# Four column sums of an attention output, interleaved with a half unit of gate products

### Which function is being tuned?

```python
o_a = gdn_chunked(q_a, k_a, v_a, g_log, beta)
o_a = rmsnorm(o_a, gdn_norm_g) * silu(gate_a)          # root mean square over each head's 128 values
y_a = einsum("bse,ed->bsd", o_a, w_o_gdn)
...
merged = sigmoid(gate_br_a) * y_a + sigmoid(gate_br_b) * y_b
x = x + einsum("bsd,de->bse", merged, w_out)
```

### What was edited?

The list of products from the sums on becomes oan 0, oan 1, gates (7, 0), oan 2, oan 3, gates (7, 1), o_gdn. The first projection no longer waits for all four results at once: it waits for the next one ahead of every second of its eight slices. ScalarE copies each half of gates 7 after the pair of roots ahead of it.

```diff
@@ TensorE
                 b = new("oan", hp)
                 pe.wait_ge(bank_free("oan", hp), used("oan", hp) - 1)
                 mm(b[:, :], ones, sq[:, hp * 512:(hp + 1) * 512], start=True, stop=True).then_inc(product_ready, 1)
-            half_unit(("gates", 7), "w_gates", hT, 0)
-            half_unit(("gates", 7), "w_gates", hT, 1)
-            pe.wait_ge(S("oa_done"), nth("oa_done", 4))
+                if hp % 2 == 1:
+                    half_unit(("gates", 7), "w_gates", hT, hp // 2)
+
+            def each_normed(k):
+                if k % 2 == 0:
+                    pe.wait_ge(S("oa_done"), nth("oa_done"))
+
             for i in range(4):
-                to_features(("o_gdn", i), "w_o_gdn", oaT)
+                to_features(("o_gdn", i), "w_o_gdn", oaT, fresh=each_normed if i == 0 else None)
@@ ScalarE
                 A_(rs[:, hp % 2, :], rs[:, hp % 2, :], ACT.Exp, scale=-0.5).then_inc(S("oa_root"), 1)
-            half_kept(7, 0)
-            half_kept(7, 1)
+                if hp % 2 == 1:
+                    half_kept(7, hp // 2)
```

### What did one profiled run look like?

One profiled execution on the slowest core, in us unless ns is written; L12 is line 12 of the kernel. 1 busy time (PEld: TensorE's weight loads), 2 busy tenths in 40 slices (PEclk: granted clock), 3 DMA queues, 4 the chain that ended last, 5 costly groups with the idle time before them and its releaser, 6 DMA issues.

```text
span 1495.2 us, 23622 instructions
## 1 busy us (share of the span) xinstructions
PE 1442.9 (97%) x9902; PEld 1159.2 (78%) x9902; DVE 528.5 (35%) x1277; ACT 322.5 (22%) x699; POOL 9.0 (1%) x76
## 2 busy tenths in 40 slices
PE   8999999999999999999999999999999988998878
PEld 6868889978888888888888888888666655655554
DVE  2536164221434330328853542014333322322222
ACT  1143311331100000121546531102111111111111
POOL 0000000000000000000000000000000000000000
PEclk9999999999999999999999999999999999999999
DMA  8343424223434324644334443376999999999997
GB/s 336 134 165 128 188 92 155 86 85 143 167 141 157 135 78 155 236 141 170 113 114 139 144 167 116 138 327 265 387 426 424 424 425 425 425 425 425 425 424 293
DMA packets 60296, 349.14 MB, mean 234 GB/s; under 512 B 12728, under 2 KB 13848, under 8 KB 21024
## 3 DMA queue, kind: packets, MB, share of 16 engines
q1 hardware_dynamic: 56880, 339.13, 57.7%
q10 hardware_dynamic: 2960, 6.40, 1.3%
q0 software_dynamic: 352, 2.11, 0.4%
HBM read 415.31 MB, written 1.51 MB: 279 GB/s over the span
## 4 chain that ended last, share of the span: by engine, by line
PE 93%; DMA 3%; issue 2%; SPq 1%; DVE 1%; ACT 0%; DVEq 0%; ACTq 0%
PE bank L396 38%; PE bank L1101 10%; PE bank L447 9%; PE bank L410 6%; PE bank L1133 5%; PE bank L1122 5%; PE bank L1145 5%; PE bank L463 3%; DMA work<-w_up_e_dram 2%; PE bank L572 1%; PE bank L528 1%; PE bank L958 1%; DMA ring<-w_down_e_dram 1%; PE bank L479 1%; PE bank L581 1%
## 5 line engine op out<-in xcount | busy, mean ns | idle before, releaser
L396 PE MATMUL bank<-hT,ring 128*128 128x256 f32 x1920 | 421.2, 380 | 0.2
L396 PEld LDWEIGHTS bank<-hT,ring 128*128 128x128 f32 x1920 | 362.6, 190 | 53.5 <-issue 5.4
L1789 DVE TENSOR_TENSOR xT<-xT,bank 128x512 f32<-128x512 f32 (+1 forms) x103 | 69.2, 672 | 288.4 <-PE bank L1122 180.1
L396 PE MATMUL bank<-work,ring 128*128 128x256 f32 x704 | 153.6, 379 | 0.0
L396 PEld LDWEIGHTS bank<-work,ring 128*128 128x128 f32 x704 | 133.5, 190 | 18.9 <-issue 1.0
L447 PE MATMUL bank<-work,ring 128*128 128x256 f32 x608 | 131.6, 379 | 0.0
L1101 PE MATMUL bank<-work 128*32 128x256 f32 x1296 | 119.8, 387 | 11.0 <-issue 11.0
L447 PEld LDWEIGHTS bank<-work,ring 128*128 128x128 f32 x608 | 115.5, 190 | 15.7
L1101 PEld LDWEIGHTS bank<-work 128*32 128x32 f32 x1296 | 62.3, 112 | 35.4 <-issue 17.5
L1122 PEld LDWEIGHTS bank<-selw,work 128*128 128x128 f32 x352 | 63.3, 189 | 34.0 <-issue 27.1
L1101 PE MATMUL bank<-ring,work 128*32 128x256 f32 x656 | 80.1, 380 | 8.6 <-issue 8.6
(11 more groups left out here) (375 smaller groups left out, 1637.8 us busy)
## 6 DMA issues: line engine op xcount, KB each, us to landing
work<-w_gate_e_dram SPq DMA_DIRECT2D x43, 1024.0 KB, 26.7
work<-w_up_e_dram SPq DMA_DIRECT2D x38, 1024.0 KB, 26.3
ring<-w_down_e_dram SPq DMA_DIRECT2D x25, 1024.0 KB, 27.0
work<-w_down_e_dram SPq DMA_DIRECT2D x25, 1024.0 KB, 26.3
ring<-w_up_dram SPq DMA_DIRECT2D x22, 1024.0 KB, 4.8
ring<-w_gate_e_dram SPq DMA_DIRECT2D x21, 1024.0 KB, 25.6
ring<-w_gates_dram SPq DMA_DIRECT2D x20, 1024.0 KB, 5.0
ring<-w_up_e_dram SPq DMA_DIRECT2D x16, 1024.0 KB, 27.1
```

Of the source, the lines that this page charges most:

```text
L396: m = mm(b[:, j * SEQ:(j + 1) * SEQ], w[:, k, j * P:(j + 1) * P], tile(k), start=(k == 0), stop=(k == kt - 1))
L1789: return v.tensor_tensor(dst, a, b, ALU.add)
```

### What were the times without the change?

| what | before |
|---|---|
| median of three runs | 1495.25 us (1494.5 to 1495.59) |
| the profiled execution, its own time | 1496.88 us |
| its span in the trace | 1495.2 us |
| TensorE matmul busy | 1442.9 us (97%) |
| TensorE weight load busy | 1159.2 us (78%) |
| VectorE busy | 528.5 us (35%) |
| ScalarE busy | 322.5 us (22%) |
| mean granted TensorE clock | 0.995 of full speed |
| TensorE's share of the chain of waits | 93% |
| L814 (the sums) | 322.7 to 329.5 us |
| L463 (gates 7) | 329.5 to 337.2 us |

### What was predicted before the run?

TensorE was taken to set the end, with bank waits deciding. The projection 2.6 us later plus about 1.1 us of clock made some 3.7 us at the end: 1499.0 us, range 1497.4 to 1500.7; slower had chance 0.72.

### Did it help?

The kernel needs nearly the same time, 0.37% more.

The changed kernel takes 1501.18 us (median of seven runs, 1500.39 to 1501.63), the kernel before beside it 1495.64 us (1494.5 to 1496.16). The ratio is 1.0037, with a 95% interval of 1.0028 to 1.0046: slower by 5.5 us. The direction was as forecast; the time lies 0.5 us above the range that was given.

What follows compares the result with a forecast made beforehand.

Steps and rivals of the forecast that it cites:

- the banks decide, and which product waits for which: Around the sums: renumbered, gates (7, 0) waits for oa 0, sum 2 for oa 1, sum 3 for oa 2, gates (7, 1) for oa 3.
- the chain from sum to next product takes 3.4 us: After sums 2 and 3: 1.13 to Ln, 1.39 to the multiply, 0.75 for it, 0.14 to TensorE, 3.4 us in all.
- the waits by pair give nothing: At the first projection: all four results are long done by its start, so waiting by pair gains nothing.
- a hole of 1.53 us stays: On TensorE at the sums: the existing hole of 1.53 us remains after the change.
- With longer holes I add about 1.1 us: Clock on TensorE from the sums to the projection: longer holes cost about 1.1 us beyond the waits.
- 2.6 us later: Start of the projection, at full clock: about 340.0 against 337.4 before, 2.6 us later.
- The sum itself: From 326.10 at full clock: gates (7, 0) ends at 329.6, sum 3 starts 333.0, gates (7, 1) 336.5, projection about 340.0.
- the half clock in sum 3 cost 0.9 us in the kernel before: Sum 3 of the kernel before: granted clock of 0.50 made it 1.97 against 1.10, about 0.9 us.
- the strongest way to no loss: Half unit in the middle keeps the clock full, later waits absorb part: 1497.0 us; within 0.2% had chance 0.24.

### Why the direction was right and the size was not

The main cause: the banks are handed out in the order of the products, and the new order put sum 3 on the bank of the third attention output and the second half of gates 7 on that of the fourth. Each of these banks is read only with the root that the sum just made, so TensorE stood still twice (2.32 and 2.23 us) for Ln, Exp and multiply. With the same order and the same waits for the projection, but other banks, the kernel took 1493.92 us instead of 1501.18; with the order of before and only the banks changed it took 1503.93. The half clock (1.2 of 2.4 GHz) that came with these holes is 2.5 of the 5.5 us lost: with ten matmuls in the holes, whose results nobody reads, the kernel took 1498.69 us.

The six traces can be laid on one scale. All kernels do the same work up to the first sum, so the column counts from the first sum's start to the projection's start, as the timelines show them:

| kernel | first sum | projection | between | against the pair waits alone | timed median, against theirs (1495.11) |
|---|---|---|---|---|---|
| before, its profiled execution | 322.69 | 337.22 | 14.53 | +0.72 | +0.44 |
| order of before, waits by pair alone | 321.57 | 335.38 | 13.81 | 0 | 0 |
| changed kernel | 322.27 | 341.61 | 19.34 | +5.53 | +6.07 |
| changed kernel, late holes filled | 321.23 | 338.32 | 17.09 | +3.28 | +3.58 |
| changed kernel, other banks | 322.67 | 334.78 | 12.11 | -1.70 | -1.19 |
| order of before, changed banks | 321.86 | 344.43 | 22.57 | +8.76 | +8.82 |

From the projection to the end of the span all six take 1157.7 to 1158.0 us, so what is lost between arrives at the end in full. Each row rests on one trace.

- That the banks decide, and which product waits for which: right. The holes stand where the renumbering puts them, each ended by VectorE's read.
- That the chain from sum to next product takes 3.4 us: right. From sum 2 (329.20) to sum 3 (332.54) it took 3.34, from sum 3 to the gates, with the clock falling, 3.46.
- That the waits by pair give nothing: right. They alone took 1495.11 us against 1495.55 (0.9987 to 1.0006).
- That a hole of 1.53 us stays: right, 1.53 us; it moved ahead of the first half unit.
- "With longer holes I add about 1.1 us" for the clock: this term failed. Against the same kernel with its late holes filled, the half clock behind them cost 19.34 - 17.09 = 2.25 us by the traces and 1501.18 - 1498.69 = 2.49 us by the times, nearly all of it in one half unit (5.78 against 3.72 us). The prediction had read 0.9 and 0.8 us of half clock in the kernel before, where the clock was down for about 3.4 us, and gave the longer holes 1.1 without working it out; after the change it was down for about 6.8 us, from 333.4 to 340.2.
- "2.6 us later" by the waits alone: too small, because a sum at full clock was set against a baseline that was not. The sum itself was right: it put the projection 340.0 - 322.69 = 17.3 us behind the first sum, and the kernel with filled holes has 17.09. But the profiled execution of before had lost 7.87 - 7.14 = 0.73 us in gates 7 to the half clock. Against the order of before at full clock (traced with the waits by pair) the waits cost 3.28 us by the traces, and by the times 1498.69 - 1495.64 = 3.05. Which share of the timed executions of before ran at full clock stays open: the profiled one took 1496.88 us, 1.24 above their median, but its first sum alone began 1.12 us later than in the execution at full clock (322.69 against 321.57).
- That the half clock in sum 3 cost 0.9 us in the kernel before: wrong. From sum 2 to gates 7 it was 329.51 - 326.10 = 3.41 us with the clock at half and 328.39 - 324.98 = 3.41 us at full clock. At full clock TensorE stood still for 0.93 us in the same place, waiting for the third output's read.
- That the half unit in the middle keeps the clock full and later waits absorb the delay, the strongest way to no loss: not so. The clock stayed at 1.00 behind the first hole and through that half unit, but fell behind the next hole, and nothing after the projection absorbed anything.

The sum in the measured sizes: by the traces 3.28 us of waits and 2.25 us of clock, by the times 3.05 and 2.49, together 5.5 us either way. The forecast had 2.6 and 1.1, and counted from 1495.25 us, where the kernel before took 1495.64 beside the changed one; these three make up the 2.2 us by which 1499.0 was too low. The half clock came with the new holes: with other banks in the same order both were gone, although the old hole of 1.53 us stayed.

The Trainium skill, page "Perfetto Trace Analysis", section "Matmuls", says that independent matmul groups should rotate through different PSUM banks, so that the read of one overlaps the products of the next. The traces agree with the aim, and show that rotating by number is not enough: here the rotation gave a sum the bank whose read depends on the sum before it, and the hole was 2.32 us; given the bank of a half unit long copied, it was none.

What was not the cause: the interleaving itself. Together with other banks it is 1.6 us faster than the kernel before (1493.92 against 1495.55, ratio 0.9979 to 0.9999, so only just clear of no change). How much of that is the order and how much the banks is not shown: the order of before with these banks was not run. By an estimate from the trace of before it might have no hole either: four sums in a row take about 3.4 us, to 326.1, and the first output's bank had been read at 325.95.

### What carries over to other kernels?

Where buffers are handed out in turn, moving one product by a place changes what every later product waits for: write the list of products with their bank beside each, and ask of each whether the reader that frees its bank depends on a product just ahead of it. Price a new hole on TensorE twice, for its length and for the clock behind it, and price the clock by an execution in which it stayed full as well as by one in which it fell. Where the hole can't be removed, work for TensorE in it can pay even if nobody reads it: ten spare matmuls took 2.5 us off here (median of ten executions, two of which gained nothing).

### What did the runs show of the hardware?

- Behind the same holes, 1.53 us and then 0.29 us around a sum of 1.10 us, the clock fell to 0.50 in one execution of that order and stayed at 1.00 in another. One trace does not tell whether a hole costs clock.
- In the changed kernel the clock stayed at 1.00 through a hole of 1.53 us and the 3.69 us of work behind it, and fell only behind the next hole, of 2.32 us, 0.8 us into the work that followed. With the banks alone changed it fell at the end of the first hole, of 2.92 us: it was at 0.50 in the stretch from 326 to 327 us, in which the next sum began.
